# Another order of the steps in part 1 and part 2 of a planned eight-core kernel

## The diff under test

Lines of part1 and of half are put in another order. No step is added or taken away, and no engine program is touched. The diff, cut to the lines that concern steps which change their place on an engine, and their neighbours:

```diff
@@ part1(k) @@
-        add(scan, "hd", fp)
         add(scan, "tf", fp, 0)
+        add(ct(0), "xb", g, ct(0, 1))
...
+        add(mp1, "mx", m - 1, 1)
...
+        add(mp1, "me", m - 1, 1)
+        add(scan, "tf", fp, 1)
...
         add(ml, "g", m, 0)
-        add(ct(0), "tp", g, ct(0, 1))
-        add(ml, "ge", m, 0)
-        add(mp1, "mx", m - 1, 1)
-        add(mp1, "me", m - 1, 1)
         add(scan, "tb", fp)
...
+        add(ml, "vn", m, 0)
+        add(ct(1), "xb", g, ct(1, 1))
+        add(scan, "hu", fp)
         add(f_ok(fn), "xs", "F", fn)
-        add(ct(1), "xb", g, ct(1, 1))
-        add(ct(1), "xa", g, ct(1, 1))
-        add(ml, "vn", m, 0)
-        add(scan, "hu", fp)
...
-        add(full, "vn", m, 1)
-        add(mn, "tr", "M", m + 1, 0)
+        add(ml, "ue", m, 2)
         add(mn, "ev", "M", m + 1, 0)
         add(ml, "u", m, 2)
-        add(ml, "ue", m, 2)
         add(k < 2, "ws", k, 2)
         add(ct(4), "xb", g, ct(4, 1))
+        add(full, "vn", m, 1)
         add(ct(4), "xa", g, ct(4, 1))
...
-        add(ml, "mx", m, 0)
+        add(ml, "ue", m, 3)
+        add(ml, "me", m, 0)
         add(ml, "u", m, 3)
         add(ct(4), "sl", g, ct(4, 1))
-        add(ml, "ue", m, 3)
-        add(ml, "me", m, 0)
+        add(ml, "mx", m, 0)
@@ half(j, c, t) @@
+            conv(p, "tp")
+            add(s_, "hd", a, j)
+            sconv(*((0, 1) if j == 0 else ()))
+            add(s_, "lx", a, j)
+            add(s_, "tb", a, j)
+            add(s_, "bt", a, j)
             conv(p, "xb", "xa")
             add(o_, "o", c, t, 0)
...
             add(s_, "tx", a, j)
-            add(s_, "lx", a, j)
+            conv(p, "sl")
             add(o_, "o", c, t, 1)
...
             conv(p + 1, "xb", "xa")
-            conv(p, "sl")
-            add(s_, "mz", a, j)
-            add(s_, "tb", a, j)
-            add(s_, "bt", a, j)
             add(s_, "cb", a, j)
-            add(s_, "mc", a, j)
+            add(o_, "o", c, t, 2)
             conv(p + 1, "tp")
-            add(o_, "o", c, t, 2)
...
-            add(s_, "zs", a, j)
+            add(s_, "mz", a, j)
             add(s_, "sg", a, j, 0)
...
             add(s_ and a < n, "m2", *nxt)
+            conv(p + 1, "sl")
...
             conv(p + 2, "xb", "xa")
-            conv(p + 1, "sl")
-            conv(p + 2, "tp")
```

More of the change, by code:

```diff
@@ L79, in part1 @@
         mp1 = 0 <= m - 1 < n
+        add(scan, "tf", fp, 0)
+        add(ct(0), "xb", g, ct(0, 1))
         add(scan, "hd", fp)
-        add(scan, "tf", fp, 0)
         add(scan, "xd", fp, 0)
+        add(ct(0), "xa", g, ct(0, 1))
+        add(mp1, "mx", m - 1, 1)
+        add(ml, "ge", m, 0)
+        add(scan, "xd", fp, 1)
+        add(ct(0), "tp", g, ct(0, 1))
+        add(mp1, "me", m - 1, 1)
+        add(scan, "tf", fp, 1)
         add(cv, "hc", g)
[L84 to L87, removed]
         add(ml, "g", m, 0)
-        add(ct(0), "tp", g, ct(0, 1))
-        add(ml, "ge", m, 0)
-        add(mp1, "mx", m - 1, 1)
-        add(mp1, "me", m - 1, 1)
         add(scan, "tb", fp)
@@ L95, in part1 @@
         add(f_ok(fn), "sq", "F", fn)
+        add(f_ok(fn), "rv", "F", fn)
         add(ml, "v", m, 0)
-        add(f_ok(fn), "rv", "F", fn)
         add(ct(0), "sl", g, ct(0, 1))
@@ L115, in part1 @@
         add(ct(2), "xb", g, ct(2, 1))
+        add(conv or ml, "cu", k)
         add(ct(2), "xa", g, ct(2, 1))
-        add(conv or ml, "cu", k)
         add(conv or ml, "ce", k)
         add(f_ok(fn), "tr", "F", fn, 0)
-        add(f_ok(fn), "ev", "F", fn, 0)
         add(ml, "u", m, 1)
         add(ml, "ue", m, 1)
+        add(f_ok(fn), "ev", "F", fn, 0)
         add(ct(2), "tp", g, ct(2, 1))
         add(ct(1), "sl", g, ct(1, 1))
+        add(k < 2, "ws", k, 0)
         add(f_ok(fn), "tr", "F", fn, 1)
+        add(mn, "sq", "M", m + 1)
         add(f_ok(fn), "ev", "F", fn, 1)
-        add(k < 2, "ws", k, 0)
-        add(mn, "sq", "M", m + 1)
-        add(k < 2, "ws", k, 1)
[L130 to L135, removed]
+        add(mn, "rv", "M", m + 1)
+        add(full, "v", m, 1)
+        add(ct(2), "sl", g, ct(2, 1))
+        add(ct(3), "xa", g, ct(3, 1))
+        add(ct(3), "xb", g, ct(3, 1))
+        add(ml, "g", m, 2)
+        add(full, "vs", m, 1)
+        add(k < 2, "ws", k, 1)
         add(mn, "xs", "M", m + 1)
-        add(ml, "g", m, 2)
+        add(mn, "tr", "M", m + 1, 0)
         add(ml, "ge", m, 2)
         add(ct(3), "tp", g, ct(3, 1))
-        add(full, "vn", m, 1)
-        add(mn, "tr", "M", m + 1, 0)
+        add(ml, "ue", m, 2)
         add(mn, "ev", "M", m + 1, 0)
         add(ml, "u", m, 2)
-        add(ml, "ue", m, 2)
         add(k < 2, "ws", k, 2)
         add(ct(4), "xb", g, ct(4, 1))
+        add(full, "vn", m, 1)
         add(ct(4), "xa", g, ct(4, 1))
         add(ct(3), "sl", g, ct(3, 1))
-        add(ml, "g", m, 3)
         add(ml, "ge", m, 3)
         add(ct(4), "tp", g, ct(4, 1))
+        add(ml, "g", m, 3)
         add(mn, "tr", "M", m + 1, 1)
         add(mn, "ev", "M", m + 1, 1)
-        add(ml, "mx", m, 0)
+        add(ml, "ue", m, 3)
+        add(ml, "me", m, 0)
         add(ml, "u", m, 3)
         add(ct(4), "sl", g, ct(4, 1))
-        add(ml, "ue", m, 3)
-        add(ml, "me", m, 0)
+        add(ml, "mx", m, 0)
         if first:
@@ L225, in half @@
             p = 3 * j
+            conv(p, "tp")
[4 more added lines that the diff above has]
+            add(s_, "bt", a, j)
             conv(p, "xb", "xa")
             add(o_, "o", c, t, 0)
-            sconv(*((0, 1) if j == 0 else ()))
-            conv(p, "tp")
-            add(s_, "hd", a, j)
             add(s_, "tx", a, j)
-            add(s_, "lx", a, j)
+            conv(p, "sl")
             add(o_, "o", c, t, 1)
             sconv(*((2, 3) if j == 0 else ()))
+            add(s_, "em", a, j, 0)
+            add(s_, "mc", a, j)
+            add(j == 1 and i < n, "hc", n + i + 1)
             conv(p + 1, "xb", "xa")
-            conv(p, "sl")
-            add(s_, "mz", a, j)
-            add(s_, "tb", a, j)
-            add(s_, "bt", a, j)
             add(s_, "cb", a, j)
-            add(s_, "mc", a, j)
+            add(o_, "o", c, t, 2)
             conv(p + 1, "tp")
-            add(o_, "o", c, t, 2)
             sconv(*((4, 5) if j == 0 else ()))
             add(i == n and j == 0, "sl", 2 * n, 5)
-            add(s_, "zs", a, j)
+            add(s_, "mz", a, j)
             add(s_, "sg", a, j, 0)
             add(s_, "ew", a, j, 0)
-            add(s_, "em", a, j, 0)
-            add(j == 1 and i < n, "hc", n + i + 1)
             add(i == n and j == 0, "shd")
+            add(s_, "zs", a, j)
             add(o_, "o", c, t, 3)
@@ L258, in half @@
             add(o_, "oe", c, t)
-            add(zv and j == 0, "gl", i)
-            add(i == 1 and j == 0, "gg")
             nxt = (a, 1) if (j == 0 and a < n) else (a + 1, 0)
             add(s_ and a < n, "m2", *nxt)
+            conv(p + 1, "sl")
+            add(i == 1 and j == 0, "gg")
+            conv(p + 2, "tp")
+            add(s_, "ye", a, j, 0)
+            zs_ = (2 * j, 2 * j + 1) if i < n else (0, 1, 2, 3) if (i == n and j == 0) else (None, None)
             conv(p + 2, "xb", "xa")
-            conv(p + 1, "sl")
-            conv(p + 2, "tp")
-            zs_ = (2 * j, 2 * j + 1) if i < n else (0, 1, 2, 3) if (i == n and j == 0) else (None, None)
             add(zv and zs_[0] is not None, "z", i, zs_[0])
             add(zv and zs_[0] is not None, "ze", i, zs_[0])
+            add(zv and j == 0, "gl", i)
             add(s_, "ym", a, j, 0)
-            add(s_, "ye", a, j, 0)
             for z_ in zs_[1:]:
@@ L274, in half @@
                 add(zv and z_ is not None, "ze", i, z_)
+            add(s_, "ye", a, j, 1)
             add(s_, "ym", a, j, 1)
-            add(s_, "ye", a, j, 1)
             conv(p + 2, "sl")
```

1 line of the change is left out of this document (added).

## The computation

```python
h = rms_norm(x, g_pre) * (1 + scale) + shift
z, xbc, dt_raw, u, v, gt = split(h @ w_in)
xbc = silu(causal_conv4(xbc))                      # 1536 channels, 4 taps
xs, bm, cm = split(xbc)
y = ssd_scan(xs, softplus(dt_raw + dt_bias), -exp(a_log), bm, cm, state) + d_skip * xs
ssd_out = y * silu(z)
v_n = layer_norm(v, g_v, beta_v)
gmlp_out = silu(gt) * u * (w_s @ v_n + b_s)        # per 128-position chunk
out = x + gate * rms_norm(concat([ssd_out, gmlp_out]) @ w_out, g_post)
```

## Baseline

| | |
|---|---|
| Median of three runs | 1607.15 us (1605.45 to 1607.49) |
| Profiled execution | 1604.11 us, span 1602.4 us (slowest core) |
| Spans of the eight cores | 1596.4 to 1602.4 us |
| Mean granted TensorE clock of the cores | 0.960 to 0.967 |
| Busy: PE, DVE, ACT, POOL | 1407.8, 1015.0, 858.9, 631.4 us |

### Profiler output for the unedited kernel

How to read it: one execution, slowest core, us unless ns; L and a number is a source line. 1 busy time by engine, 2 the same in 40 slices (tenths; PEclk the granted TensorE clock), 3 DMA queues, 4 the chain that set the end, 5 groups by cost and what they waited for, 6 DMA issues and landing times.

```text
span 1602.4 us, 34306 instructions; the slowest of 8 cores (1596.4 to 1602.4 us)
## 1 busy us (share of the span) xinstructions
PE 1407.8 (88%) x11841; PEld 999.9 (62%) x11958; DVE 1015.0 (63%) x2076; ACT 858.9 (54%) x1489; POOL 631.4 (39%) x478
## 2 busy tenths in 40 slices
PE   5667999889898889998977999999999999999766
PEld 2345767667666776676754666666666666666542
DVE  0256756767767677765644667666677767666633
ACT  1246545655565555554543466666655666666531
POOL 0201212222222222212124366666666666666564
PEclk9768999999999999999997999999999999999987
DMA  8995212334344222211124222211222222212112
GB/s 238 198 186 170 81 40 74 100 106 107 87 100 106 80 80 80 80 54 61 49 76 118 75 80 80 76 58 67 80 80 80 80 80 80 80 68 72 41 62 105
DMA packets 75735, 144.82 MB, mean 90 GB/s; under 512 B 9613, under 2 KB 46487, under 8 KB 75567
## 3 DMA queue, kind: packets, MB, share of 16 engines
q1 hardware_dynamic: 55599, 104.31, 19.6%
q0 software_dynamic: 19968, 38.31, 11.2%
HBM read 121.02 MB, written 38.39 MB: 99 GB/s over the span
## 4 chain that ended last, share of the span: by engine, by line
PE 49%; DVE 25%; issue 9%; ACT 6%; POOL 5%; DMA 4%; DVEq 0%; SPq 0%; ACTq 0%; POOLq 0%; another core or an unknown queue 0%
PE psG L923 13%; PE psX L959 11%; DVE acc L1488 11%; PE psO L1155 8%; PE psO L982 5%; POOL EW L860 3%; DVE tmpo L1700 3%; DVE ZS L1667 2%; DMA wx<-w_in 2%; ACT EW L1388 2%; DVE xs L1419 2%; ACT hM L1236 1%; DVE stats L1543 1%; ACT L1287 1%; PE psQ L1085 1%
## 5 line engine op out<-in xcount | busy, mean ns | idle before, releaser
L1488 DVE SCALAR_TENSOR_TENSOR acc<-psX,smallc,acc 128x256 f32<-128x256 f32 (+1 forms) x1092 | 443.0, 471 | 88.1 <-ACT acc L1259 88.1
L959 PE MATMUL psX<-hT,wx 128*128 128x259 bf16 (+1 forms) x2912 | 364.3, 279 | 47.7 <-DVE acc L1488 41.5
L1259 ACT ACTIVATE acc<-psX,smallc 128x256 f32<-128x256 f32 (+1 forms) x364 | 198.5, 561 | 303.6 <-PE psX L959 303.2
L959 PEld LDWEIGHTS psX<-hT,wx 128*128 128x128 bf16 x2912 | 281.3, 99 | 125.0 <-issue 60.8
L860 POOL TENSOR_TENSOR EW<-EW,mCBT 128x1024 bf16<-128x1024 bf16 x66 | 139.6, 2127 | 202.5 <-ACT EW L1388 202.4
L755 POOL TENSOR_TENSOR small<-small,smallc 128x2 f32<-128x2 f32 (+1 forms) x33 | 23.0, 697 | 383.2 <-DVE small L1429 383.2
L923 PE MATMUL psG<-hM,wg 128*128 128x256 bf16 (+1 forms) x1088 | 127.9, 271 | 37.6 <-ACT hM L1236 17.7
L923 PEld LDWEIGHTS psG<-hM,wg 128*128 128x128 bf16 x1088 | 101.6, 99 | 55.3 <-issue 44.0
L923 PE MATMUL psG<-hM,wu 128*128 128x256 bf16 (+1 forms) x1088 | 126.4, 269 | 5.1 <-ACT EX L1304 3.4
L923 PE MATMUL psG<-hT,wz 128*128 128x256 bf16 (+1 forms) x1088 | 128.5, 272 | 1.4 <-ACT bufB L1346 1.1
L1155 PE MATMUL psO<-wout,gC 128*128 128x512 bf16 x494 | 122.2, 391 | 7.2 <-DVE tmpo L1700 5.5
(11 more groups left out here) (183 smaller groups left out, 2244.0 us busy)
## 6 DMA issues: line engine op xcount, KB each, us to landing
xin<-xp SPq DMA_DIRECT2D x32, 512.0 KB, 4.4
xin<-xc SPq DMA_DIRECT2D x32, 512.0 KB, 4.6
res<-xc SPq DMA_DIRECT2D x32, 512.0 KB, 4.6
yc<-res POOLq DMA_DIRECT2D x32, 512.0 KB, 4.0
ada<-w_ada SPq DMA_DIRECT2D x8, 1024.0 KB, 11.8
ht_scr<-hM SPq DMA_DIRECT2D x16, 512.0 KB, 2.7
gc_scr<-bufC SPq DMA_DIRECT2D x16, 512.0 KB, 2.6
hT<-ht_scr SPq DMA_DIRECT2D x16, 512.0 KB, 4.4
```

What stands on the lines that cost most here:

```text
L959: r = e.matmul(dst, lhsT=wx[:, kc, (2 * t + c) * 128:(2 * t + c + 1) * 128], rhs=hT[g % 2][:, kc, 4:132] if g == 2 * n else hT[g % 2][:, k ...
L1259: e.activation(out=dst, in_=src, func=AF.Identity, scale=cw[:, i, 3:4], bias=cb[:, i:i + 1]).then_inc(acc_full, 1)
L1488: op = e.scalar_tensor_tensor(out=dst, in0=src, scalar=cw[:, i, k:k + 1], in1=dst, op0=ALU.mult, op1=ALU.add)
```

## On the chip

Change in run time: -1.6%.

| | before | after |
|---|---|---|
| Median of the runs | 1607.15 us | 1582.0 us (1579.9 to 1582.45) |
| Ratio | | 0.9844, interval 0.983 to 0.986 |
| Profiled execution, span | 1604.11, 1602.4 us | 1582.45, 1580.8 us |
| Predicted | | 1578, range 1571 to 1592 |

What follows compares the result with a forecast made beforehand. TensorE was taken to set the time, so reordering recovers only its idle time: 15 x 1.63 + 14 x 0.07 = 25.4 us, plus 3.3, gives 28.7 off; on the 1607.15 us median 1578, range 1571 to 1592, own range 1573 to 1584.

Steps and rivals of the forecast that it cites:

- g3: Part 1, TensorE's g3: its 1.23 us wait for ACT's hM copies, queued behind vn(m,1), goes; 1.40 us gained.
- u3: Part 1, TensorE's u3: with mx(m,0) behind it, it waits for ge3 and starts 1.63 us earlier; bounds 1.73 and 1.4.
- g0: Part 1, start of the next iteration: mx(m-1,1) moved ahead fills g0's wait for the first XDD; gain 0.07 us.
- Halo copy: Part 1, POOL's copy behind vhat: it comes later, costing nought to 0.2 us in six weight-transfer iterations; taken as nought.
- xs F: Part 1, DVE step moved behind vn(m,0) and hu: same DVE work in another order, next xin load 1.3 us later; nought.
- Ends, and what moves: Weight-bound start, part 1's last iteration and hand-over: nought, bounds -1.7 to +1.7 us; plus the list of steps moved per engine.
- Part 2: Half of part 2: a closed loop holds it; only tb's 0.11 us leaves, 3.3 us over 30 halves, bounds nought and 8.5.
- Sum: Whole kernel: 25.4 us from part 1 and 3.3 from part 2, 28.7 us off in all.

Runs made afterwards that it cites:

- part 1 alone: The changed kernel with the old order of part 2's half, so only part 1's iteration has the new order: 1582.7 us, ratio to before 0.985.

## Looking back

### Why the prediction was right, and where it was off

- **g3.** Right in mechanism and size: 1.40 us were predicted, 1.39 measured with that move alone.
- **u3.** Right in mechanism; I took 0.23 us beyond g3, and the rows show 0.33 (8.00 - 6.28 - 1.39). u3 followed g3 near the upper bound, because ACT's line from vhat to ge3 fits exactly under g3. Over 15 iterations that is 1.4 us more than summed.
- **g0.** mx fills the wait for XDD as predicted; with u3's share it measured 0.40 together, against 0.30 taken.
- **Halo copy.** Mis-sized: I wrote nought to 0.2 us for six iterations and took nought. It was 0.15 us in four and 0.5 in two of them (0.3 of that the copy's), and k = 3 and 11 are 0.2 to 0.3 long as well. The twelve iterations gave 19.6 us, where 12 x 1.78 = 21.4.
- **xs F.** I took nought for it, and no row speaks against that.
- **Ends, and what moves.** I put start and ends at nought with 1.7 us either way, and my list of what moves left out ws in the first two iterations. In the weight-bound iteration k = 1 the kernels with the whole new order of part 1 lose 1.2 us or more (42.35 and above), and those with vn(m,1) or mx moved alone don't (41.09, 41.26). The loss is complete before xb4 and so ahead of xs F, which comes later in that iteration; it is TensorE's lower clock behind the longer wait, as shown above. The halves around the samples took 1.3 us more in this execution; but there four kernels with the old half took 73.2 to 73.8 us (the one before, part 1 alone, vn(m,1), mx) and four with the new one 73.5 to 74.4, so most of that is spread. All of it lies within the bound.
- **Part 2.** Right: tb's 0.11 us per half, 3.27 us over 27 halves; moving mz gave nothing, the table load and sl cost nothing that shows in the changed kernel. That the loop runs through em0, em1, the power, tmpo and the taps, against what the chain of waits says, is shown by the run that cut it.
- **Sum.** 28.7 predicted, 25.2 measured. 1.4 more at u3, 1.8 lost to halo copies and odd iterations, 1.2 in k = 1 and 1.3 around the samples: 28.7 + 1.4 - 4.3 = 25.8. That the surplus at u3 made up for a third of these losses is luck. The range held the time, the forecast's own range (1573 to 1584) too.

### What to carry to other kernels

A wait is worth its idle time where what releases it was only late by its place in a queue, as the hM copies behind vn(m,1) were; where it hangs on a loop through other engines, what is taken away at one step of the loop comes back at the next, so trace the loop first and look for the work that stands in it by queue order alone (here em1 ahead of a 0.56 us power; putting that power and what it needs ahead of em1 was worth 20 us). The chain of waits follows semaphores and can name another releaser than the step just ahead in an in-order queue, so check it against that engine's own timeline. Where a small copy sits behind transfers in a queue, sum that queue once more for the iterations that carry transfers, since a margin that is wide in a plain iteration can be gone there.

### What the runs showed that was not expected

With its loop cut, TensorE worked through a half without a gap (20.59 of 20.60 us) with all eight cores at it, and the granted clock stayed at 1.00 (2.4 GHz) in these windows. POOL is kept for 0.83 us by issuing one weight transfer, nearly four times the 0.22 us of the halo copy behind it. Where TensorE does wait, the wait can cost more than its idle time: behind 4.0 us of it in k = 1 the granted clock was 0.50 (1.2 GHz) for the next 4.65 us. And three moves that shorten the waits they aim at made part 1 2.5 us slower per iteration: 1.8 us of new waiting came from ue1's place in DVE's queue, and 2.4 us stood at xs M, which the timeline puts down to ACT's line.
